# Expert layers of a two-layer encoder: token group per PSUM bank, VectorE block transposes, and down rows loaded to match

## The edit

- The four column groups of bank b now hold token group b with streams 0 to 3, in `up` and in `down`; `units` is gone.
- `act_transposes`, its two calls and its semaphore are gone. `act_out` transposes on VectorE in 32 by 32 blocks, SBUF to SBUF, right after the products: within the 32 partitions of a stream, element (token t, column 16 r + c) goes to (row r, chunk c, token t) in part 0, and likewise with 12 in part 1. So a chunk holds every sixteenth (twelfth) hidden column.
- The down rows are loaded to match: the rows of a part are taken as (partition, chunk), so a partition's rows for a tile are consecutive in memory, and the next partition's begin 16 or 12 rows (64 or 48 KB) further on. Tiles, sizes and their order stay.
- y now has a stream on each 32 partitions, so it is stored in four DMAs, `places` makes 24 matmuls instead of 8, and the last products are 24 for each block of tokens, with 32 rows each, into four banks of 256 columns. `add_rows` makes 8 additions of 256 columns instead of 4 of 512.

```
-def units(b):
-    return [(g, g, b) for g in range(TOKEN_GROUPS)] + [(TOKEN_GROUPS, b, STREAMS - 1)]
...
-                row = PART_COL[part] + k * STREAM[part] + (j - PART_CHUNKS[part][0]) * P
+                part, first, n = DOWN[t]
+                rows = moe_w_down[0, e][PART_COL[part]:PART_COL[part] + STREAMS * STREAM[part], :]
                 sp.dma_start(raw_slot[slot][:, 0:n * D_MODEL].rearrange("p (c n) -> p c n", c=n),
-                             moe_w_down[0, e][row:row + n * P, :].rearrange("(c p) n -> p c n", p=P)).then_inc(slot_landed[slot], 16)
+                             rows.rearrange("(p c) n -> p c n", p=P)[:, first:first + n, :]).then_inc(slot_landed[slot], 16)
...
-                    sp.dma_start(rows[:, 0:TOKEN_GROUPS * Y_STREAM], y_raw[0:SLOTS, :]).then_inc(y_stored, 16)
-                    sp.dma_start(rows.rearrange("(b p) n -> p b n", p=TOKENS)[:, :, TOKEN_GROUPS * Y_STREAM:],
-                                 y_raw[SLOTS:P, :].rearrange("p (b n) -> p b n", b=TOKEN_GROUPS)).then_inc(y_stored, 16)
+                    for s in range(STREAMS):
+                        sp.dma_start(rows[:, :, s * Y_STREAM:(s + 1) * Y_STREAM],
+                                     y_raw[s * TOKENS:(s + 1) * TOKENS, :].rearrange("p (b n) -> p b n", b=TOKEN_GROUPS))\
+                            .then_inc(y_stored, 16)
...
                     for b in range(TOKEN_GROUPS):
-                        dve.wait_ge(actT_done, item * (PARTS * TOKEN_GROUPS) + (part * TOKEN_GROUPS + b + 1))
-                        v = bank[3 + b][:, 0:n * P].rearrange("p (j t) -> p j t", t=P)
-                        nc.vector.tensor_copy(actT[part][:, b, :, :], v[:, :, 0:SLOTS])
-                        nc.vector.tensor_copy(actT[part][:, STREAMS - 1, :, b * TOKENS:(b + 1) * TOKENS], v[:, :, SLOTS:P])\
+                        dve.wait_ge(act_ready, item * (PARTS * TOKEN_GROUPS) + (part * TOKEN_GROUPS + b + 1))
+                        nc.vector.transpose(actT[part][:, b], act_cols(b, part).rearrange("p (t c) -> p c t", t=TOKENS))\
                             .then_inc(actT_ready, 1)
...
-                        nc.tensor.matmul(bank[3][0:SLOTS, t * P:(t + 1) * P], choose[:, t, :], ident, start=True, stop=True)
                         for b in range(TOKEN_GROUPS):
                             col = b % 2 * SEQ + t * P
-                            last = nc.tensor.matmul(bank[3 + b // 2][SLOTS:P, col:col + P],
-                                                    choose[:, t, b * TOKENS:(b + 1) * TOKENS], ident, start=True, stop=True)
+                            for s in range(STREAMS):
+                                last = nc.tensor.matmul(bank[3 + b // 2][s * TOKENS:(s + 1) * TOKENS, col:col + P],
+                                                        choose[:, t, b * TOKENS:(b + 1) * TOKENS], ident, start=True, stop=True)
...
                         if kind == "u" and part and c == 0:
-                            pe.wait_ge(actT_ready, item * (PARTS * TOKEN_GROUPS) + part * TOKEN_GROUPS)
+                            pe.wait_ge(act_ready, item * (PARTS * TOKEN_GROUPS) + part * TOKEN_GROUPS)
...
-                            for g, i, s in units(b):
-                                last = nc.tensor.matmul(bank[first_bank + b][g * TOKENS:(g + 1) * TOKENS, 0:width],
-                                                        pickedT[:, c, i * TOKENS:(i + 1) * TOKENS],
+                            for s in range(STREAMS):
+                                last = nc.tensor.matmul(bank[first_bank + b][s * TOKENS:(s + 1) * TOKENS, 0:width],
+                                                        pickedT[:, c, b * TOKENS:(b + 1) * TOKENS],
                                                         w[:, s * width:(s + 1) * width], start=c == 0, stop=c == DC - 1)
...
-                up("g", 1, lambda: act_transposes(0))
+                up("g", 1)
                 up("u", 1)
                 for t in range(len(DOWN)):
                     down(t)
-                    if t == 1:
-                        act_transposes(1)
...
+                    for b in range(TOKEN_GROUPS):
+                        for y in (y_hi, y_lo):
+                            for s in range(STREAMS):
+                                rows = slice(s * TOKENS, (s + 1) * TOKENS)
+                                last = nc.tensor.matmul(bank[SCATTER_BANKS[t][s]][:, 0:Y_STREAM],
+                                                        placeT[rows, b * SEQ + t * P:b * SEQ + (t + 1) * P],
+                                                        y[rows, b * Y_STREAM:(b + 1) * Y_STREAM], start=b == 0 and y is y_hi,
+                                                        stop=b == TOKEN_GROUPS - 1 and y is y_lo)
```

More of the change, by code:

```diff
@@ L67 @@
 Y_STREAM = D_MODEL // STREAMS
-CHUNKS = EXPERT_DIM // STREAMS // P
-PART_CHUNKS = (range(0, COLS // P), range(COLS // P, CHUNKS))
-STREAM = [len(js) * P for js in PART_CHUNKS]
+STREAM = (COLS, EXPERT_DIM // STREAMS - COLS)
+ACT_COL = (0, STREAM[0])
+CHUNKS = [STREAMS * width // P for width in STREAM]
 PART_COL = (0, STREAMS * STREAM[0])
 MOE_RING = 16
-SCATTER_BANKS = (3, 4, 5, 2)
+SCATTER_BANKS = ((3, 4, 5, 2), (6, 7, 0, 1))
+SINGLES = 4
 C_IDENT = 0
@@ L159, in down_tiles @@
 def down_tiles():
[L161 to L167, removed]
+    tiles = [(0, c, 2) for c in range(0, CHUNKS[0], 2)]
+    tiles += [(1, c, 1) for c in range(SINGLES)]
+    return tiles + [(1, c, 2) for c in range(SINGLES, CHUNKS[1], 2)]
 DOWN = down_tiles()
@@ L466, in act_cols @@
         def act_cols(b, part):
-            return act_rows[b][:, part * STREAM[0]:part * STREAM[0] + STREAM[part]]
+            return act_rows[b][:, ACT_COL[part]:ACT_COL[part] + STREAM[part]]
         def y_place(b):
@@ L1710, in up @@
                             after()
-                def act_transposes(part):
-                    js = PART_CHUNKS[part]
-                    for b in range(TOKEN_GROUPS):
-                        pe.wait_ge(act_ready, item * (PARTS * TOKEN_GROUPS) + (part * TOKEN_GROUPS + b + 1))
-                        for n, j in enumerate(js):
-                            last = nc.tensor.transpose(bank[3 + b][:, n * P:(n + 1) * P], act_rows[b][:, j * P:(j + 1) * P], ident)
-                        last.then_inc(actT_done, 1)
                 def down(t):
@@ L1730, in down @@
                     for b in Y_ORDER:
-                        for n, (k, j) in enumerate(DOWN[t]):
-                            for g, i, s in units(b):
+                        for n in range(n_chunks):
+                            for s in range(STREAMS):
                                 col = n * D_MODEL + s * Y_STREAM
-                                last = nc.tensor.matmul(y_place(b)[g * TOKENS:(g + 1) * TOKENS, :],
-                                                        actT[part][:, k, j - PART_CHUNKS[part][0], i * TOKENS:(i + 1) * TOKENS],
+                                last = nc.tensor.matmul(y_place(b)[s * TOKENS:(s + 1) * TOKENS, :],
+                                                        actT[part][:, b, first_chunk + n, :],
                                                         w[:, col:col + Y_STREAM], start=t == 0 and n == 0,
-                                                        stop=final and n == len(DOWN[t]) - 1)
+                                                        stop=final and n == n_chunks - 1)
                         if final and b == Y_ORDER[0]:
@@ L1757, in expert @@
                     return
+                pe.wait_ge(y_ready, on_chip(item) * TOKEN_GROUPS)
                 for t in range(BLOCKS):
-                    tok = slice(t * P, (t + 1) * P)
-                    whole, rest = [bank[SCATTER_BANKS[2 * t + i]] for i in range(2)]
-                    if t == 0:
-                        pe.wait_ge(y_ready, on_chip(item) * TOKEN_GROUPS)
-                    for y in (y_hi, y_lo):
-                        last = nc.tensor.matmul(whole[:, :], placeT[0:SLOTS, tok], y[0:SLOTS, 0:512], start=y is y_hi, stop=y is y_lo)
-                    last.then_inc(scattered, 1)
-                    for y in (y_hi, y_lo):
-                        nc.tensor.matmul(rest[:, 0:Y_STREAM], placeT[0:SLOTS, tok], y[0:SLOTS, 512:], start=y is y_hi, stop=y is y_lo)
                     for b in range(TOKEN_GROUPS):
                         for y in (y_hi, y_lo):
-                            last = nc.tensor.matmul(rest[:, Y_STREAM:], placeT[SLOTS:P, b * SEQ + t * P:b * SEQ + (t + 1) * P],
-                                                    y[SLOTS:P, b * Y_STREAM:(b + 1) * Y_STREAM], start=b == 0 and y is y_hi,
-                                                    stop=b == TOKEN_GROUPS - 1 and y is y_lo)
+                            for s in range(STREAMS):
+                                rows = slice(s * TOKENS, (s + 1) * TOKENS)
[3 more added lines that the diff above has]
+                                                        stop=b == TOKEN_GROUPS - 1 and y is y_lo)
```

53 lines of the change are left out of this document (25 added, 28 removed).

## The computation

```
def swiglu(h, w_gu, w_down):
    g, u = jnp.split(h @ w_gu, 2, axis=-1)
    return (jax.nn.silu(g) * u) @ w_down

for e in range(8):
    out = out + gates[:, e:e + 1] * swiglu(ht, w_gu[e], w_down[e])
```

## Baseline

| | us |
|---|---|
| median of 3 runs | 1547.59 |
| lowest and highest run | 1544.92, 1549.46 |
| span of the profiled execution | 1543.7 |
| TensorE busy in the span | 1502.6 |
| VectorE busy | 476.6 |
| ScalarE busy | 348.5 |

### Profiler output for the unedited kernel

One profiled execution on the slowest core, in us unless ns is written; L12 is line 12 of the kernel. 1 busy time (PEld: TensorE's weight loads), 2 busy tenths in 40 slices (PEclk: granted clock), 3 DMA queues, 4 the chain that ended last, 5 costly groups with the idle time before them and its releaser, 6 DMA issues.

```text
span 1543.7 us, 33907 instructions
## 1 busy us (share of the span) xinstructions
PE 1502.6 (97%) x15785; PEld 941.5 (61%) x15785; DVE 476.6 (31%) x737; ACT 348.5 (23%) x509; POOL 102.0 (7%) x127
## 2 busy tenths in 40 slices
PE   6999999999999999899999999999999999999997
PEld 5898889999889887445335335345345345345344
DVE  4875785555678567110010010010010010010021
ACT  4545753333455574100000000000000000000000
POOL 5502000100121001100000000000000000000000
PEclk9999999999999999999999999999999999999998
DMA  9545356655554349899999999999999999999980
GB/s 299 192 150 140 128 187 207 236 188 191 164 191 149 112 132 414 285 356 414 408 380 415 395 396 417 390 394 418 387 401 419 384 401 419 379 408 418 401 356 30
DMA packets 145460, 468.84 MB, mean 304 GB/s; under 512 B 9889, under 2 KB 64353, under 8 KB 128929
## 3 DMA queue, kind: packets, MB, share of 16 engines
q1 hardware_dynamic: 142000, 456.44, 78.2%
q0 software_dynamic: 2176, 6.29, 1.7%
q10 hardware_dynamic: 1136, 3.87, 0.7%
HBM read 460.67 MB, written 9.05 MB: 304 GB/s over the span
## 4 chain that ended last, share of the span: by engine, by line
PE 93%; DVE 4%; DMA 1%; POOL 1%; ACT 1%; issue 0%; SPq 0%; ACTq 0%; POOLq 0%; DVEq 0%
PE bank L1705 37%; PE bank L1734 19%; PE bank L1402 10%; PE bank L1403 10%; PE bank L1404 10%; DMA w_slot<-in_w_in 1%; PE bank L1717 1%; PE bank L1438 1%; PE bank L1467 1%; DVE w_slot_lo L492 1%; PE bank L1453 1%; PE bank L1653 0%; PE bank L1663 0%; PE bank L1524 0%; DVE probT_rope L1063 0%
## 5 line engine op out<-in xcount | busy, mean ns | idle before, releaser
L1705 PE MATMUL bank<-w_slot,a 128*32 128x512 f32 (+1 forms) x5376 | 510.7, 539 | 0.7 <-ACT a L983 0.7
L1705 PEld LDWEIGHTS bank<-w_slot,a 128*32 128x32 f32 x5376 | 178.8, 110 | 322.2 <-issue 319.1
L492 DVE TENSOR_TENSOR w_slot_lo<-w_slot,w_hi_lo 128x2048 fp32r<-128x2048 f32 (+1 forms) x93 | 213.2, 2300 | 106.0 <-ACT w_hi_lo L485 105.3
L485 ACT CAST w_hi_lo<-w_slot 128x2048 fp32r<-128x2048 f32 (+1 forms) x93 | 173.9, 1877 | 126.9 <-PE bank L1404 114.8
L1734 PE MATMUL bank<-w_slot,b 128*32 128x256 f32 x3072 | 170.3, 379 | 0.0
L1312 DVE TENSOR_TENSOR a<-a,bank 128x512 f32<-128x512 f32 (+1 forms) x16 | 9.9, 621 | 518.2 <-PE bank L1705 518.2
L1734 PEld LDWEIGHTS bank<-w_slot,b 128*32 128x32 f32 x3072 | 98.3, 110 | 67.2 <-issue 4.4
L1402 PE MATMUL bank<-w_hi_lo,a_lo 128*128 128x512 f32 x312 | 123.6, 396 | 9.8 <-DVE a_lo L1039 4.5
L1402 PE MATMUL bank<-b_lo,w_hi_lo 128*128 128x256 f32 x448 | 127.0, 283 | 0.8 <-DVE b_lo L1039 0.8
L1404 PE MATMUL bank<-b_lo,w_slot_lo 128*128 128x256 f32 x448 | 126.8, 283 | 0.0
L1403 PE MATMUL bank<-b_lo,w_hi_lo 128*128 128x256 f32 x448 | 126.8, 283 | 0.0
(11 more groups left out here) (191 smaller groups left out, 1326.0 us busy)
## 6 DMA issues: line engine op xcount, KB each, us to landing
w_slot<-in_moe_w_gu SPq DMA_DIRECT2D x112, 1024.0 KB, 10.8
w_slot<-in_moe_w_gu SPq DMA_DIRECT2D x112, 768.0 KB, 9.8
w_slot<-in_moe_w_down SPq DMA_DIRECT2D x80, 1024.0 KB, 9.4
w_slot<-in_w_in SPq DMA_DIRECT2D x44, 1024.0 KB, 5.1
w_slot<-in_ffn_w_gu SPq DMA_DIRECT2D x22, 1024.0 KB, 5.1
w_hi<-in_moe_w_gu SPq DMA_DIRECT2D x16, 1024.0 KB, 13.1
w_slot<-in_moe_w_down SPq DMA_DIRECT2D x32, 512.0 KB, 8.9
w_hi<-in_moe_w_down SPq DMA_DIRECT2D x16, 1024.0 KB, 10.4
```

What stands on the lines that cost most here:

```text
L485: nc.scalar.copy(hi_slot[n % HI_RING][:, 0:WIDTH[n]], raw[:, 0:WIDTH[n]]).then_inc(hi_ready, 1)
L492: eng.tensor_tensor(lo, raw, hi, ALU.subtract).then_inc(lo_ready, 1)
L1705: last = nc.tensor.matmul(bank[first_bank + b][g * TOKENS:(g + 1) * TOKENS, 0:width], pickedT[:, c, i * TOKENS:(i + 1) * TOKENS], w[:, s * ...
```

## Forecast, written ahead of the run

TensorE was taken to set the pace. Transposes -23.0, places -0.3 and tail -0.5 sum to -23.8 us: span near 1519.9, plus 3.9 gives 1523.8 us. Its own range was 1518 to 1534, the stated range 1518 to 1540.

## Timing with the edit

Change in run time: -1.7%.

| | before | after |
|---|---|---|
| median of the runs, us | 1546.26 (4 runs, 1544.77 to 1549.46) | 1519.70 (4 runs, 1517.49 to 1525.58) |
| span of the profiled execution, us | 1543.7 | 1523.8 |
| from the first expert product to the end of the span, us | 913.9 | 887.5 |
| of it, start of the first pass to start of the eighth (seven periods), us | 785.7 | 765.6 |

The ratio of the medians is 0.9827, interval 0.9807 to 0.9846: 26.6 us faster. The forecast was 23.8 us faster, at 1523.8 us. The profiled executions differ in something that the change doesn't touch. The experts start at 636.33 us after and at 629.83 before, and over all kernels of this study that start lies between 625.9 and 636.3. So I compare the stage of the experts, not the spans: 913.9 - 887.5 = **26.4 us**.

A forecast was written before the change was run, and what follows sets the result against it.

The forecast's parts named there:

- What bounds: Expert passes: TensorE sets the pace at 112.24 us a pass, although DMA looks full with a share of 1.02.
- The transposes, 23.0: Expert passes: transposes leaving TensorE save 2.87 us a pass, including 0.14 for each change over; 23.0 us over eight.
- The stream order, 0: Quads of expert matmuls: four different streams in a quad neither cost nor gain time; 0 us.
- VectorE: Activations in each pass: six VectorE transposes at 0.6 us each, covered by 30 us in part 0 and 18 in part 1.
- The y stores, 0: End of a pass: four stores instead of two cost 0; at worst one load is 0.8 us later.
- The down loads, 0: Down weight loads with new addresses: same bytes, rate between 408 and 418 GB/s, cost 0 because 16 slots of lead cover it.
- the worst case: Down loads with DMA wholly saturated, no byte earlier: 21.0 us of lead against 21.7 of gain, TensorE waits about 1 us.
- Rivals A and B: Down loads: A, 5% slower, about 1537 us, chance 0.12; B, below about 375 GB/s, 1565 us at 356, chance 0.06.
- 411 GB/s: DMA rate TensorE will want in a shortened pass: 44.9 MB in 109.4 us; near 410 GB/s expected over a pass.
- Places, -0.3: Last pass only: places' matmuls go from 1.9 us to 1.6 in overlapping quads, -0.3 us; upper end +4.3.
- The tail, -0.5: Last y part to last add: overlapped products and eight adds give -0.5 us; ends of -1.5 and, serial, +5.5.
- My execution's overhead beside the span, 3.9 us: Whole program: median of the runs, 1547.6 us, lies 3.9 above the profiled span of 1543.7; kept unchanged in the forecast.

The follow-up runs named there:

- run 1: Changed kernel with its 21 transposes a pass put back on TensorE in the old places, results unread: 1542.06 us, ratio 0.9970.
- run 3: Kernel before with only the stream order changed, four column groups taking one token group with four streams: 1546.07 us, ratio 0.9999.
- run 4: Changed kernel with each VectorE transpose made four times in the eight passes: 1516.72 us, ratio 0.9811.
- run 2: Changed kernel with down rows loaded side by side as before, so they don't match their activations: 1519.07 us, ratio 0.9819.
- run 11: Kernel before with the token count read into every engine's register one pass earlier, ahead of the last pass: 1545.43 us, ratio 0.9995.
- run 10: Changed kernel with next tokens transposed by VectorE, their rows scattered in memory so one transfer fills all 128 partitions: 1517.76 us, ratio 0.9830.
- run 5: Changed kernel without half of the products of down tiles 4 and 5 in each pass: 1512.10 us, ratio 0.9769.
- run 9: Changed kernel with next tokens transposed by VectorE, loaded by four transfers of 32 partitions, w_gu read with rows (p c): 1519.06 us, ratio 0.9833.

## Afterwards

### Why the prediction was right

**What bounds: right.** TensorE alone paced the kernel before, and runs 1 and 3 leave no other cause. The DMA share of 1.02 pointed the other way; the chain and the even periods outweighed it, rightly.

**The transposes, 23.0: right to the step.** 2.87 us a pass was forecast, 112.24 - 109.37 = 2.87 measured. The 0.14 for each change over, read off a difference between two equal pieces (5.32 against 5.18), held.

**The stream order, 0:** right (run 3). **VectorE:** the term was mis-sized, 1.02 and 0.83 us against my 0.6; covered, as counted (run 4). The row I took it from, a product, was no guide to a transpose with a strided source. **The y stores, 0:** right, the next load 0.1 us later.

**The down loads, 0: right, for the reason given.** The step was that a saturated DMA would use up the lead: 21.0 us of lead for 21.7 of gain. In fact 17.0 of 23.3 were used up, as the new rows take a little less DMA time than the old ones. With the old rows (run 2) all of it goes, at no loss that the time shows: the worst case as I had put it, to within some us. Rivals A and B, a slower pattern, fall. But the claim that 411 GB/s would be reached was wrong in its ground: plain stretches do 419, a pass with its 96-partition transfer only some 402. A look at the 8 us from 769, with 283 GB/s, would have shown it; I had read those from 784.

**Places, -0.3:** -1.0. Mis-sized on both sides. Before, the 456 records that take 47.01 us in other passes take 1425.74 + 39.28 - 1415.69 = 49.33 with places among them: they cost 2.3, where I had taken a quad of L1705 off and got 1.9. After, 7.72 + 1.31 + 64.44 = 73.47 against 72.16: they cost 1.3, where twelve quads at 0.13 had made 1.6.

**The tail, -0.5:** -2.5 in the profiled execution, up to -3.8 in others. This is the term that was mis-sized most, and it has three parts. Timelines of VectorE and SyncE, the output's issue to landing, and the window of the last products (columns as in rows 3), after:
```profile
1514.15 3.23 DVE L1318 SCALAR_TENSOR_TENSOR x_sb<-bank,b,x_sb 128x256 f32<-128x256 f32 x8 [1.09 <-PE bank L1744]
```
```profile
1517.45 0.40 SPq L650 DMA_DIRECT2D out_x<-x_sb  x1
```
```profile
out_x<-x_sb SPq DMA_DIRECT2D x1, 1024.0 KB, 5.9
```
```profile
1513.00:1514.80 1.80, 1.68 (x48) 1.50 (x48) 0.71 (x3) 0.00 (x0) 0.00 (x0) 1.00 0.01 5
```
and the last two before:
```profile
1539.17 0.39 SPq L658 DMA_DIRECT2D out_x<-x_sb  x1
```
```profile
out_x<-x_sb SPq DMA_DIRECT2D x1, 1024.0 KB, 4.2
```
First, products and adds: 1513.12 to 1517.38 is 4.3 us, 5.45 before, so -1.2. The quads overlap, and eight adds of 0.4 follow one another without a gap, as the sum had it. But some 1.0 of the 1.2 is the clock's. Before, TensorE's granted clock fell from 2.4 to 1.2 GHz 2.2 us after these products began, and block 1's took 2.8 us where block 0's took 1.9. After, all 48 are done in 1.7 us, at the full clock (1.00 in the window); I had counted block 1 at the half. In both kernels the engine had stood idle for 1.3 us before them.

Second, the output is issued 0.07 us after the last add, not 3.1: **-3.1**. I had ended my sum at the last add and taken the rest as fixed. By the records of VectorE's sequencer the read and the branch now pass while adds are still queued (branch at 1515.78, the next instruction at 1516.36, last add until 1517.38), and that hides the read's 0.9 us. It doesn't hide the rest: with the old 2.9 us behind the branch the output could not have been issued before 1518.6. That delay itself fell to 0.6 us, in this kernel and in all nine others here with the new tail; it is 2.8 to 2.9 in the kernel before and in runs 3 and 11. Why is open. An empty queue alone doesn't make it: in the kernel before, ScalarE passes its own branch in 0.5 us (1530.16 to 1530.65) with nothing queued. The branch jumps over the code of the later rounds, and the change alters VectorE's code there too, so the jump itself is a rival to the queued adds; neither was tried alone.

Third, the output landed 5.9 us after issue instead of 4.2: +1.8. In seven of the other nine it took 4.6 to 4.7 us (4.7 in run 1, 4.6 in run 10), and the whole tail there is 11.0 to 11.1 us; in two it took 5.9 and 6.0.

**The sum:** -20.1 for seven periods, -3.9 for the last pass (2.9 and 1.0), -2.5 for the tail: -26.5, against 26.4 in the stage. My execution's overhead beside the span, 3.9 us, was an accident of one run: the profiled execution after took 1525.58 us, 1.8 over its span. Of the 4.1 us between the forecast's 1523.8 and the measured 1519.70, 1.3 are the median before, 1546.26 where I had 1547.59; the other 2.8 are the tail (2.0), the places (0.7) and rounding. The forecast's own range, 1518 to 1534, held the result.

### What to carry to other kernels

When two resources look full, the chain decides which one to relieve; then work out the lead of the other, pass by pass: a deep ring can pay for a finite number of passes, and the next improvement may find it empty (run 5 lost 13 of 20 us to that). A small transfer to fewer than all partitions can cost far more than its bytes; give it the full 128, or lay the data out in memory so that it gets them, and look at the lead again: it was mended here for passes of 109.4 and 108.4 us, not of 106.8. And carry the sum of a tail to the last instruction, not to the last arithmetic.

### What had not been expected

- 384 KB to 96 partitions lower the rate of everything around them to 283 to 301 GB/s for 8 to 10 us; 512 KB to 128 partitions pass at 417. Four transfers to 32 partitions each are no better than one to 96.
- The busy share of the DMA stays at 1.01 to 1.02 whether it moves 400 GB/s paced by TensorE, 415, or 297; it says nothing about reserve.
- Down tiles in 8 KB pieces with a pitch of 64 KB land every 2.49 us for 1 MB, in 4 KB pieces side by side every 2.55.
- By the records of VectorE's sequencer, the instruction behind the branch that skips the later rounds came 2.8 to 2.9 us after it in the three kernels with the old tail, and 0.6 us after it in the ten with the new one.
- VectorE's transpose of 32 x 32 blocks takes 2.0 to 2.4 ns for each fp32 element of a partition (1015 ns for 512, 833 for 384, and 614 for 256 in run 9), half again the time of a product of the same width.
